# Modulation sums moved ahead of the attention heads, an earlier forget-gate chain, and score tiles weighted on their way out of PSUM

**Profiler page.** How to read it: one execution, slowest core, us unless ns; L and a number is a source line. 1 busy time by engine, 2 the same in 40 slices (tenths; PEclk the granted TensorE clock), 3 DMA queues, 4 the chain that set the end, 5 groups by cost and what they waited for, 6 DMA issues and landing times. The chain is left out here.

```text
span 433.8 us, 5018 instructions; the slowest of 8 cores (429.1 to 433.8 us)
## 1 busy us (share of the span) xinstructions
PE 374.9 (86%) x1810; PEld 301.7 (70%) x1810; DVE 272.9 (63%) x408; ACT 227.3 (52%) x356; POOL 43.3 (10%) x48
## 2 busy tenths in 40 slices
PE   5837999999989999898759995794958999999993
PEld 2736888899989965465458774583736888887872
DVE  1489998565477003432023897349678999998885
ACT  3546553671491243246541653083375988887671
POOL 0204943000110010002420000000000000000000
PEclk9987999999999999998889999697798999999998
DMA  7999996401598769481503935179995999999961
GB/s 200 327 310 297 283 253 210 137 2 50 128 274 249 235 176 319 127 267 39 165 0 105 314 114 169 75 218 318 345 372 200 272 309 316 340 329 319 316 223 48
DMA packets 26956, 94.90 MB, mean 219 GB/s; under 512 B 3186, under 2 KB 3314, under 8 KB 26932
## 3 DMA queue, kind: packets, MB, share of 16 engines
q1 hardware_dynamic: 26932, 94.59, 69.1%
HBM read 94.06 MB, written 0.52 MB: 218 GB/s over the span
## 5 line engine op out<-in xcount | busy, mean ns | idle before, releaser
L225 DVE TENSOR_TENSOR wlo<-xraw,whi 128x1024 fp32r<-128x1024 f32 x54 | 65.0, 1222 | 15.7 <-ACT whi L218 14.7
L218 ACT ACTIVATE whi<-xraw 128x1024 fp32r<-128x1024 f32 x54 | 55.9, 1058 | 15.6 <-PE ps L242 10.1
L240 PE MATMUL ps<-whi,uhi 128*128 128x296 f32 (+1 forms) x128 | 40.9, 320 | 1.1 <-DVE wlo L225 1.1
L241 PE MATMUL ps<-wlo,uhi 128*128 128x296 f32 (+1 forms) x128 | 40.7, 318 | 0.0
L242 PE MATMUL ps<-whi,ulo 128*128 128x296 f32 (+1 forms) x128 | 40.7, 318 | 0.0
L225 DVE TENSOR_TENSOR wlo<-raw,whi 128x1024 fp32r<-128x1024 f32 (+1 forms) x32 | 38.2, 1205 | 2.7 <-ACT whi L218 2.7
L218 ACT ACTIVATE whi<-raw 128x1024 fp32r<-128x1024 f32 (+1 forms) x32 | 33.1, 1045 | 11.6 <-DMA raw<-in_panels 8.9
L240 PE MATMUL ps<-whi,u2hi 128*128 128x512 f32 x88 | 36.2, 412 | 1.2 <-DVE u2lo L1347 0.7
L241 PE MATMUL ps<-wlo,u2hi 128*128 128x512 f32 x88 | 35.1, 399 | 0.0
L242 PE MATMUL ps<-whi,u2lo 128*128 128x512 f32 x88 | 35.0, 398 | 0.0
L210 DVE SCALAR_TENSOR_TENSOR raw<-raw,csil 128x1024 f32<-128x1024 f32 x27 | 32.9, 1247 | 1.7 <-DMA raw<-in_w_ada 1.5
(11 more groups left out here) (285 smaller groups left out, 786.0 us busy)
## 6 DMA issues: line engine op xcount, KB each, us to landing
xraw<-in_panels SPq DMA_DIRECT2D x54, 512.0 KB, 13.4
raw<-in_panels SPq DMA_DIRECT2D x42, 512.0 KB, 11.5
raw<-in_w_ada SPq DMA_DIRECT2D x27, 512.0 KB, 6.4
xp<-in_panels SPq DMA_DIRECT2D x16, 512.0 KB, 6.9
xp<-in_w_ada SPq DMA_DIRECT2D x11, 512.0 KB, 6.9
xraw<-in_w_ada SPq DMA_DIRECT2D x10, 512.0 KB, 9.1
arena<-in_x SPq DMA_DIRECT2D x4, 1024.0 KB, 11.6
xp<-in_panels SPq DMA_DIRECT2D x3, 444.0 KB, 8.5
```

Source lines behind the costliest of these rows:

```text
L218: act.activation(m.whi[:, nth(n) % SLOTS, 0:width(n)], raw(m, n), ACT.Copy).then_inc(m.w_hi, 1)
L225: dve.tensor_tensor(m.wlo[:, nth(n) % SLOTS, 0:width(n)], raw(m, n), m.whi[:, nth(n) % SLOTS, 0:width(n)], ALU.subtract).then_inc(m.w_lo, 1)
L240: pe.matmul(out, lhs[0], rhs[0], start=start, stop=False)
L241: pe.matmul(out, lhs[0], rhs[1], start=False, stop=False)
```

**Old kernel.**

| | us |
|---|---|
| timed runs | 434.34 and 457.95, median 446.14 |
| the profiled execution | 435.53 |
| its span on the slowest core (eight cores: 429.1 to 433.8) | 433.8 |
| TensorE (PE) busy | 374.9 (86%) |
| VectorE (DVE) busy | 272.9 (63%) |
| ScalarE (ACT) busy | 227.3 (52%) |
| GpSimd (POOL) busy | 43.3 (10%) |

**Computes.**

```python
ada = jax.nn.silu(c) @ w_ada[l] + b_ada[l]             # 6 x 1024 sums of 1024 products
sh1, sc1, gt1, sh2, sc2, gt2 = jnp.split(ada, 6, axis=-1)
u = rmsnorm(h, g_mix[l]) * (1.0 + sc1) + sh1
z = u @ w_in[l]           # q, k, v, output gate, i and f gates, q_lat, kv_lat, k_rope, gate_m, gate_a
# mLSTM: b = cumsum(log f); decays exp(b_t - b_s + i_s - m_t); s = (q k^T) * d^-0.5 * decays
num, den = s @ v, sum(s);  hm = num / max(|den|, exp(-m_t)), normed, times sigmoid(o)
# attention: 8 heads, softmax(q k^T * scale) @ v through the latent
y = sigmoid(gate_m) * (hm @ w_branch_m) + sigmoid(gate_a) * (oa @ w_branch_a)
h = h + gt1 * (y @ w_out)                              # first use of gt1
u2 = rmsnorm(h, g_ffn[l]) * (1.0 + sc2) + sh2
h = h + gt2 * ((silu(g_) * up) @ w_ffn_out)            # first use of gt2
```

**Change tried.** All 48 sums are made before the heads' loop: some move into the keys' convolutions, six stand at the end of the project stage, 32 to 39 stand among the steps of the mix stage, and 40 to 47 between the first maxima and the copies of the numerators; the loads are reordered to match. The chain from the forget gates to the rows of decays (`rows_done`, `r_ready`, `rb_done`) comes ahead of the query steps on TensorE and ScalarE. VectorE reads a score tile from PSUM and multiplies it by scale and decays in one instruction; ScalarE's copy and GpSimd's multiplication are gone. The gate panels are interleaved with the score tiles in another way.

```diff
-LOAD_VALUES = (*run(P_LV, 3), *ada(16, 2), P_V, *run(P_QM, 4), *run(P_QL, 2), *ada(18, 4), P_V + 1, P_V + 2, *ada(22, 3), P_V + 3, *ada(25, 3),
-               *run(P_OM, 4), *run(P_G, 4))
-LOAD_GATES = (*run(P_G + 4, 4), *ada(28, 2), *run(P_G + 8, 4), *ada(30, 2))
-LOAD_LAST_GATES = (*run(P_G + 12, 4), *ada(32, 2), *run(P_BM, 2))
-LOAD_BRANCH = (*ada(34, 2), P_BM + 2, *ada(36, 2), P_BM + 3, *ada(38, 6), *run(P_BA, 4))
-LOAD_TAIL = (*ada(44, 4), *run(P_OUT, NPANEL - P_OUT))
+LOAD_VALUES = (*run(P_LV, 3), *ada(16, 2), P_V, *ada(18, 4), *run(P_QM, 4), *run(P_QL, 2), *ada(22, 2), P_V + 1, P_V + 2, *ada(24, 2), P_V + 3,
+               *ada(26, 2), *run(P_OM, 4), *ada(28, 4), *run(P_G, 4))
+LOAD_GATES = (*run(P_G + 4, 4), *ada(32, 4), *run(P_G + 8, 4))
+LOAD_LAST_GATES = (*ada(36, 2), *run(P_G + 12, 2), *ada(38, 2), *run(P_G + 14, 2), *ada(40, 8), *run(P_BM, 4))
+LOAD_BRANCH = run(P_BA, 4)
+LOAD_TAIL = run(P_OUT, NPANEL - P_OUT)
...
             dots(16, 2)
             keys_in(0)
             keys_in(1)
+            dots(18, 1)
             keys_conv(0)
             keys_conv(1)
             keys_in(2)
             keys_in(3)
+            dots(19, 1)
+            low(P_V, 1)
+            dots(20, 2)
             keys_conv(2)
-            low(P_V, 1)
             keys_conv(3)
-            dots(18, 2)
...
-            dots(20, 2)
+            dots(22, 2)
...
-            dots(22, 2)
             low(P_V + 2, 1)
-            dots(24, 1)
+            dots(24, 2)
             low(P_V + 3, 1)
-            dots(25, 3)
+            dots(26, 6)
...
-            for t in range(NC):
-                pool.wait_ge(st_ready, t + 1)
-                pool.wait_ge(d_ready, t + 1)
-                pool.tensor_tensor(st[:, t, :], st[:, t, :], dd[:, t % 4, :], ALU.mult).then_inc(sw_ready, 1)
...
-            def scores_t(t):
-                act.wait_ge(st_done, t + 1)
-                act.activation(st[:, t, :], banks(m, 3), ACT.Copy, scale=MD ** -0.5).then_inc(st_ready, 1)
...
-                    act.wait_ge(sw_ready, t - 3)
+                    act.wait_ge(st_ready, t - 3)
...
-            scores_t(0)
-            act.wait_ge(qup_done, 1)
-            for half in range(2):
-                act.activation(q[:, 4 * half:4 * half + 4, :], kn(banks(m, 4 + half, 4 * AQK), 4), ACT.Copy).then_inc(q_ready, 1)
-            scores_t(1)
             gate(0)
-            scores_t(2)
-            act.wait_ge(qn_done, 1)
-            act.activation(qn[:, :, :], kn(m.ps[0:NOPE, 6 * BANK:8 * BANK], AH), ACT.Copy).then_inc(qn_ready, 1)
-            gate(1)
-            scores_t(3)
-            act.wait_ge(qr_done, 1)
-            for to in (0, 2 * ROPE):
-                act.activation(qr[to:to + ROPE, :, :], kn(m.ps[0:ROPE, 4 * BANK:6 * BANK], AH), ACT.Copy).then_inc(qr_ready, 1)
-            scores_t(4)
             act.wait_ge(rb_done, 1)
             act.activation(rb[:, :], banks(m, 2), ACT.Copy).then_inc(rb_ready, 1)
             act.activation(ecol[:, :], banks(m, 0, MH), ACT.Exp).then_inc(e_col, 1)
             decays(0)
-            scores_t(5)
+            act.wait_ge(qup_done, 1)
+            for half in range(2):
+                act.activation(q[:, 4 * half:4 * half + 4, :], kn(banks(m, 4 + half, 4 * AQK), 4), ACT.Copy).then_inc(q_ready, 1)
+            decays(1)
+            gate(1)
+            act.wait_ge(qn_done, 1)
+            act.activation(qn[:, :, :], kn(m.ps[0:NOPE, 6 * BANK:8 * BANK], AH), ACT.Copy).then_inc(qn_ready, 1)
+            decays(2)
+            act.wait_ge(qr_done, 1)
+            for to in (0, 2 * ROPE):
+                act.activation(qr[to:to + ROPE, :, :], kn(m.ps[0:ROPE, 4 * BANK:6 * BANK], AH), ACT.Copy).then_inc(qr_ready, 1)
+            decays(3)
             gate(2)
             act.wait_ge(qabs_done, 1)
             for half in range(2):
                 act.activation(qabs[:, 4 * half:4 * half + 4, :], kn(banks(m, 6 + half), 4), ACT.Copy, scale=col(m, "g_kv")).then_inc(qabs_ready, 1)
-            decays(1)
-            scores_t(6)
-            decays(2)
-            scores_t(7)
-            decays(3)
-            decays(4)
-            decays(5)
+            for t in range(4, NC):
+                decays(t)
             gate(3)
...
-                if h == 0:
-                    decays(6)
-                    decays(7)
...
+            dots(32, 1)
             dve.wait_ge(rows_done, 1)
...
+            dots(33, 2)
+            dve.wait_ge(rb_ready, 1)
+            dve.tensor_tensor(kn(rbm[:, :], MH), kn(rb[:, :], MH), m.const[:, K_TMASK:K_TMASK + P].unsqueeze(1).broadcast_to([P, MH, P]),
+                              ALU.add).then_inc(rbm_ready, 1)
...
-            dots(28, 2)
+
+            def scores_t(t):
+
+                dve.wait_ge(d_ready, t + 1)
+                dve.wait_ge(st_done, t + 1)
+                dve.scalar_tensor_tensor(out=st[:, t, :], in0=banks(m, 3), scalar=MD ** -0.5, in1=dd[:, t % 4, :], op0=ALU.mult, op1=ALU.mult).then_inc(st_ready, 1)
+
+            scores_t(0)
+            dots(35, 1)
+            scores_t(1)
+            scores_t(2)
             dve.wait_ge(qr_ready, 2)
             dve.tensor_tensor(qr[QL:QL + ROPE, :, :], kn(m.ps[0:ROPE, 4 * BANK:6 * BANK], AH), qr[0:ROPE, :, :], ALU.subtract).then_inc(qr_split, 1)
-            dots(30, 2)
-            dve.wait_ge(rb_ready, 1)
-            dve.tensor_tensor(kn(rbm[:, :], MH), kn(rb[:, :], MH), m.const[:, K_TMASK:K_TMASK + P].unsqueeze(1).broadcast_to([P, MH, P]),
-                              ALU.add).then_inc(rbm_ready, 1)
+            scores_t(3)
+            dots(36, 2)
...
+            scores_t(4)
+            scores_t(5)
+            scores_t(6)
+            scores_t(7)
...
+            dots(38, 2)
             maxima(0)
             maxima(1)
+            dots(40, 8)
+            dve.wait_ge(m.ada_done, NADA)
+            c = COLS["b_gt1"][0]
+            dve.tensor_tensor(m.gcol[:, :], m.ada[:, 4 * KT:6 * KT], m.cols[:, c:c + 2 * KT], ALU.add).then_inc(m.gcol_ready, 1)
...
-                if h < 6:
-                    dots(32 + 2 * h, 2)
-                if h in (3, 4, 5, 6):
-                    split_lo(dve, m, P_BM + h - 3)
+                if h in (1, 3, 5, 6):
+                    split_lo(dve, m, P_BM + (1, 3, 5, 6).index(h))
...
-            gates(0, range(4))
+            gates(0, range(2))
+            pe.wait_ge(a_ready, 1)
+            for n, src in enumerate((amax[:, :], a_[:, OWN, :], b_[:, :])):
+                mm = pe.transpose(m.ps[0:MH, n * P:(n + 1) * P], src, m.ident)
+            mm.then_inc(rows_done, 1)
             pe.wait_ge(m.qlat_ready, 1)
             pe.wait_ge(m.v_drained, 8)
             for k in range(QR // P):
                 mm = pe.transpose(banks(m, 2)[:, k * P:(k + 1) * P], m.qlat[:, k * P:(k + 1) * P], m.ident)
             mm.then_inc(cqt_done, 1)
-            scores_t(0)
+            gates(0, range(2, 4))
+            pe.wait_ge(r_ready, 1)
+            pe.wait_ge(cqt_ready, 2)
+            for h in range(MH):
+                pe.matmul(banks(m, 2)[:, h * P:(h + 1) * P], m.ident[0:MH, h:h + 1].broadcast_to([MH, P]), r_[:, :], start=True, stop=True)
+            pe.transpose(banks(m, 0, MH), negm[:, :], m.ident[0:MH, 0:MH]).then_inc(rb_done, 1)
             pe.wait_ge(w_landed, 64)
             pe.wait_ge(ckvt_split, 2)
-            pe.wait_ge(cqt_ready, 2)
             for half in range(2):
                 for k in range(QR // P):
                     mm = pe.matmul(banks(m, 4 + half, 4 * AQK), cqt[:, k, :], wuq[:, k, half * 4 * AQK:(half + 1) * 4 * AQK], start=k == 0, stop=k == QR // P - 1)
             mm.then_inc(qup_done, 1)
-            scores_t(1)
             gates(1, range(2))
-            pe.wait_ge(a_ready, 1)
-            for n, src in enumerate((amax[:, :], a_[:, OWN, :], b_[:, :])):
-                mm = pe.transpose(m.ps[0:MH, n * P:(n + 1) * P], src, m.ident)
-            mm.then_inc(rows_done, 1)
-            scores_t(2)
-            gates(1, range(2, 4))
+            scores_t(0)
             pe.wait_ge(q_ready, 2)
             pe.wait_ge(krt_split, 1)
             for h in range(AH):
                 mm = pe.transpose(m.ps[0:NOPE, 6 * BANK + h * P:6 * BANK + (h + 1) * P], q[:, h, 0:NOPE], m.ident)
             mm.then_inc(qn_done, 1)
-            scores_t(3)
+            gates(1, range(2, 4))
+            scores_t(1)
             pe.wait_ge(qrot_ready, 2)
             for h in range(AH):
                 mm = pe.transpose(m.ps[0:ROPE, 4 * BANK + h * P:4 * BANK + (h + 1) * P], qrot[:, h, :], m.ident)
             mm.then_inc(qr_done, 1)
-            gates(2, range(2))
-            scores_t(4)
-            gates(2, range(2, 4))
-            pe.wait_ge(r_ready, 1)
-            for h in range(MH):
-                pe.matmul(banks(m, 2)[:, h * P:(h + 1) * P], m.ident[0:MH, h:h + 1].broadcast_to([MH, P]), r_[:, :], start=True, stop=True)
-            pe.transpose(banks(m, 0, MH), negm[:, :], m.ident[0:MH, 0:MH]).then_inc(rb_done, 1)
-            scores_t(5)
```

(35 more changed lines are left out.)

**Effect.** New time over old: 1.0112, so slower.

The change makes the kernel slightly slower: 440.96 us median after, 435.59 before, ratio 1.0112 (95% interval 1.0081 to 1.0143), where 421.5 was forecast. The ratio and its interval leave out executions in which the cores of one die ran at a lower clock than the others. The profiled execution spans 438.8 us on its slowest core, 5.0 more than the 433.8 of before.

The account below looks back on a forecast made before the run. TensorE was taken to set the pace, with holes in the mix stage, heads' loop and tail. Gains 4.5 + 3 + 5.5 + 4 = 17 us, less 4 for late loads, took about 434.5 to 421.5 us, range 414 to 429.

Parts of the forecast that it names:

- The waits for GpSimd (4.5 us) and for the last gate drain (3.0 us) go: Mix stage: with score tiles emptied already weighted, TensorE regains 4.5 us from GpSimd and about 3 of ScalarE's drain.
- The heads' loop gives back 5.5 us without its sums: Heads' loop: modulation sums stand between maxima and copies, whose four holes total 7.2 us; removing them returns about 5.5.
- The tail gives back 4 us: Tail: four sums, 4.9 us, stand ahead of the gated product while TensorE waits 6.4; moving them wins about 4 us.
- The third of the last gate panels comes 2 us late: Gate panels: four buffers carry eight loads; a 4.5 us load is covered by some 3 us of work, 2 us lost.
- The numerators' copies come 3 us late: Under the numerators (9.0 us): eight sums need 9.8 us and a second round of loads, delaying copies about 3 us.
- The sum ahead of the forget-gate rows: Mix stage: a sum put ahead of these rows might stall TensorE by a load's 4.5 us; named only as a risk.
- its case for the other side: Loads and the sum before the forget-gate rows stall TensorE 4.5 us in four places, 18 in all, giving about 436.
- 17 won and 4 lost: Whole kernel: gains of 4.5, 3, 5.5 and 4 us add to 17; 4 of 5 us of late loads are subtracted.

**Why the prediction was wrong.**

The main cause: two VectorE steps on TensorE's path were put behind modulation sums whose pieces of `w_ada` land late. TensorE waits 11.5 us before the rows of decays and 10.7 us before the first head's transposes. With the first of these sums moved behind the chain and the last eight into the heads' loop, the kernel took 454.2 us against 467.7 of before on the same chip, 2.8% less; the unmoved change took 466.2 against 467.8 on another chip with the same time of before. At full clock, where the change lost, the first sum's place alone is more than the loss: cores with a mean clock above 0.93 have a median span of 432.8 us before, 435.4 after, and 423.0 (eight cores) with only that sum moved. Even with both moves the kernel is no faster than the rest of the change alone, with all sums and loads as before, which took 453.5 us; moving the last eight itself makes a new wait of 6.0 us.

- *The waits for GpSimd (4.5 us) and for the last gate drain (3.0 us) go.* Right in mechanism, too small in size. Both are gone. The earlier chain and the new weighting alone, with loads and sums as before, took 453.5 us against 467.7 on the same chip, 14.2 less. Two waits for the drains of other gate panels, 2.4 us, are gone with them. Before, the granted clock was 0.73 from 200 to 205 us and 0.83 from 210 to 230, beside these waits; in the kernel with this part alone it was 1.00 from 203 to 230 us, and the numerators took 7.3 us instead of 9.0. The sum priced neither those drains nor the clock; how much of the difference each makes was not taken apart.
- *The heads' loop gives back 5.5 us without its sums.* Right: the stretch from the first transposes to the tail fell from 48.9 to 41.7 us, 7.2 less, and the wait on the copy from 7.2 to 0.2.
- *The tail gives back 4 us.* Right in mechanism, too large in size: the wait fell from 6.4 to 2.1 us, the stretch by 2.6, since the gated product then stood behind VectorE's splitting of the branch panels, which waited 4.5 us for ScalarE's rounding in the trace of after.
- *The third of the last gate panels comes 2 us late.* Right: 2.4 us.
- *The numerators' copies come 3 us late.* Mis-sized, the other step that failed: the wait is 10.7 us, where before it was 0.9. The step counted VectorE's 9.8 us of sums against the 9.0 us of numerators, but two maxima of 1.3 us stand ahead of the sums, the numerators themselves took 7.3 us, and the sums ran at the pace of their loads, 1.8 us each. With the loads of these eight pieces left out the wait was 4.7 us.
- *The sum ahead of the forget-gate rows.* This is the step that failed most. The prediction named it only in its case for the other side, at a load's 4.5 us, and did not count it in its sum. The wait was 11.5 us. The 4.5 us was the median of three loads, asked for one at a time in the heads' loop. Here eight panels and 1.25 MB of query weights were asked for in the 11 us ahead of the piece, behind a queue at 298 GB/s, and it landed 13.6 us after its issue. With that one sum behind the chain the wait fell to 2.4 us (on a core at full clock) and the kernel took 457.3 us, where the unmoved change took 466.2.

The Trainium skill, page "DMA: Bandwidth & Descriptors", section "Issuing engines are not separate DMA queues" and the rules for kernel authors, say that the transfers of a core share the same 16 DMA engines, and advise to issue a DMA early and wait on it late. The trace fits, though all weights here are asked for by one engine: 512 KB landed 4.5 us after its issue in one stretch and 13.6 us in another, and moving only the wait, with the order of loads kept, took most of the first hole away.

In numbers, forecast 17 won and 4 lost. Measured on the two traces: the stretch to the numerators loses 7.6 us net, the numerators and their copies 8.0, the heads, the tail and what follows win 10.5.

The change lost 1.1% where it was first timed and nothing (0.998) on a chip on which most cores were granted 0.81 of the clock up to 203 to 206 us. Between cores alike in clock it is 2.6 us longer at full clock (a mean above 0.93) and 2.3 us shorter at the low one (0.81 to 0.86), and moving the first sum gained 12.4 us at full clock and 6.6 at the low one. So the first hole costs less at the low clock. In part this is because work that it holds up runs behind the end of the low stretch: 8.7 us less waiting at 0.81 of the clock are an estimated 7.0.

What stays open: why the first sum's place is worth as much as 12.4 us at full clock, where its wait shrank by 8 to 9 us; and how before itself waits at the low clock, of which there is no profile. That the chain and the weighting alone win as much at full clock rests on four cores (median span 419.2 us at a mean clock of 0.96), where the eight cores of the profiled execution of before (0.941 to 0.954) had 429.1 to 433.8.

**What to carry to other kernels.**

Work taken out of a busy loop is paid for where it is put: before placing it ahead of a step on the critical path, ask when its data lands. Price a load by the bytes already asked for ahead of it, not by the median of a stretch with few loads, and put optional work behind the short chain that another engine waits for. Try the parts of a mixed change apart: here one part alone was worth 3%, and the other took that back.

**What the runs showed of the hardware.**

TensorE's clock had a level between its two usual ones. In the kernel with the earlier chain and the new weighting alone the slowest core was granted 0.81 from 60 to 203 us with TensorE busy all the time, 1.00 from 205 to 275 us, and 0.81 again from 345 to 440 us. In the profiled executions of the experiments each core that had 0.81 in the mix stage came back to 1.00 between 203 and 206 us after its first instruction, whether TensorE had waited 10 us, 2 us or not at all before; why at this time is not known. Behind a wait of 10 us the clock was 0.50 for some 6 us of work, and behind one of 1.8 us for about 6 us as well (188 to 194 us), then 0.81 again. The kernel before took 435.6 us where it was first timed and 467.7 us on the two chips of the experiments.

The Trainium skill, page "TensorE: Matmul & The Clock Gate", section "Seeing it yourself", tells of a peak-current limiter that takes a whole die to 13/16 of the clock once three of its cores run dense matmuls, and holds it while the load lasts. 13/16 is 0.81, and the records agree in the figure. They differ in the rest. In one execution of the kernel with only the first sum moved behind the chain, cores 0, 1, 6 and 7 had 1.00 from 60 to 160 us and cores 2 to 5 had 0.81, so that either die (cores 0 to 3, 4 to 7) had both. And the clock rose to 1.00 at 203 to 206 us while TensorE was busy without a gap. With the same kernel on all eight cores, before and after had 1.00 on each core from 60 to 160 and from 345 to 425 us in the profiled executions where they were first timed.
